# Moving a 68-step state recurrence from GpSimd to VectorE in a hybrid decode step on Trainium2

**Profile.** One profiled execution on the slowest core, in us unless ns is written; L12 is line 12 of the kernel. 1 busy time (PEld: TensorE's weight loads), 2 busy tenths in 40 slices (PEclk: granted clock), 3 DMA queues, 4 the chain that ended last, 5 costly groups with the idle time before them and its releaser, 6 DMA issues.

```text
span 1074.3 us, 15993 instructions; the slowest of 8 cores (1062.6 to 1074.3 us)
## 1 busy us (share of the span) xinstructions
PE 1018.6 (95%) x6202; PEld 695.2 (65%) x6202; DVE 776.8 (72%) x988; ACT 607.5 (57%) x741; POOL 311.3 (29%) x509
## 2 busy tenths in 40 slices
PE   6999999999999999899888998999999999999998
PEld 4899999999788886455544564544444444444444
DVE  6866778545765548667555987877788888877876
ACT  6413344323443537556844777676666776766665
POOL 2684440465998888421220000000000000000000
PEclk9999999999999999999998999999999999999999
DMA  8422130222655659999997999999999999999996
GB/s 276 142 101 67 52 138 21 90 79 99 219 197 178 211 199 309 281 330 334 327 338 234 328 332 336 326 338 329 332 333 328 336 331 335 332 331 334 329 340 205
DMA packets 75595, 270.63 MB, mean 252 GB/s; under 512 B 10156, under 2 KB 10324, under 8 KB 74812
## 3 DMA queue, kind: packets, MB, share of 16 engines
q1 hardware_dynamic: 69120, 251.12, 70.5%
q0 software_dynamic: 5248, 18.22, 5.3%
q10 hardware_dynamic: 1152, 0.28, 0.1%
HBM read 268.40 MB, written 1.18 MB: 251 GB/s over the span
## 4 chain that ended last, share of the span: by engine, by line
PE 52%; DMA 30%; DVE 11%; ACT 4%; issue 2%; SPq 0%; POOL 0%; POOLq 0%; ACTq 0%; DVEq 0%
PE ps L456 24%; DMA w_raw<-w_up 15%; DMA w_raw<-w_down 10%; PE ps L446 8%; DVE w_lo L432 7%; PE ps L442 7%; PE ps L443 6%; ACT w_hi L424 3%; DMA page<-cache_v,idx 2%; DMA w_raw<-w_gate 2%; PE ps L1189 1%; DMA x_raw<-x_t 1%; DMA w_raw<-w_out 1%; PE ps L1203 1%; PE ps L1462 1%
## 5 line engine op out<-in xcount | busy, mean ns | idle before, releaser
L432 DVE TENSOR_TENSOR w_lo<-w_raw,w_hi 128x1024 fp32r<-128x1024 f32 x464 | 569.4, 1237 | 261.6 <-ACT w_hi L424 255.4
L424 ACT ACTIVATE w_hi<-w_raw 128x1024 fp32r<-128x1024 f32 x464 | 488.8, 1059 | 425.6 <-PE ps L456 140.0
L456 PE MATMUL ps<-xn_hi,w_hi 128*128 128x258 f32 x768 | 161.2, 291 | 9.8 <-ACT xn_hi L850 9.8
L456 PE MATMUL ps<-xn_lo,w_hi 128*128 128x258 f32 x768 | 157.0, 286 | 0.3 <-DVE xn_lo L1660 0.2
L442 PE MATMUL ps<-w_hi,x_hi 128*68 128x512 f32 x352 | 140.3, 399 | 4.6 <-ACT w_hi L424 4.0
L443 PE MATMUL ps<-w_hi,x_lo 128*68 128x512 f32 x352 | 138.5, 393 | 0.0
L456 PEld LDWEIGHTS ps<-xn_hi,w_hi 128*128 128x128 f32 x768 | 121.2, 191 | 12.9 <-issue 10.6
L456 PEld LDWEIGHTS ps<-xn_lo,w_hi 128*128 128x128 f32 x768 | 120.0, 191 | 1.5 <-DVE xn_lo L1660 1.1
L446 PE MATMUL ps<-w_lo,x_hi 128*68 128x512 f32 x352 | 115.3, 409 | 5.7 <-DVE w_lo L432 1.0
L456 PE MATMUL ps<-xn_hi,w_lo 128*128 128x258 f32 x768 | 102.1, 286 | 0.0
L456 PEld LDWEIGHTS ps<-xn_hi,w_lo 128*128 128x128 f32 x768 | 97.6, 192 | 0.8 <-issue 0.8
(11 more groups left out here) (387 smaller groups left out, 1267.8 us busy)
## 6 DMA issues: line engine op xcount, KB each, us to landing
w_raw<-w_up SPq DMA_DIRECT2D x176, 512.0 KB
w_raw<-w_down SPq DMA_DIRECT2D x88, 512.0 KB
w_raw<-w_gate SPq DMA_DIRECT2D x64, 512.0 KB
w_raw<-w_kvu SPq DMA_DIRECT2D x48, 512.0 KB, 4.8
w_raw<-w_out SPq DMA_DIRECT2D x32, 512.0 KB
w_raw<-w_q SPq DMA_DIRECT2D x16, 512.0 KB
w_raw<-w_br_ssm SPq DMA_DIRECT2D x16, 512.0 KB
w_raw<-w_br_att SPq DMA_DIRECT2D x16, 512.0 KB
```

Source lines behind the costliest of these rows:

```text
L424: act.activation(w_hi[hi_slot[n]][:, :], w_raw[s][:, :], ACT.Copy).then_inc(s_hi, 1)
L432: eng.tensor_tensor(w_lo[s][:, :], w_raw[s][:, :], w_hi[hi_slot[n]][:, :].bitcast(F32), ALU.subtract)\
L456: mm = pe.matmul(ps[:, bank + half, 0:HT], w[:, kt * P:(kt + 1) * P], x[:, s * KW + kt, half * HT:(half + 1) * HT], start=first, stop=last ...
```

**Starting point.**

- Time, median of 3 (lowest to highest): 1085.93 us (1083.3 to 1085.97)
- The profiled execution: its time, its span: 1076.12 us, 1074.3 us
- Busy: PE, DVE, ACT, POOL: 95%, 72%, 57%, 29% of the span
- Recurrence on POOL, first to last operation: 273.1 to 429.6 us
- First rest unit on PE: 410.9 us
- PE's waits for K pages, 340 to 600 us: 3.8 us (weight load) and 3.0 us (matmul)
- Mean DMA share and rate, 410 to 440 us, 480 to 500 us: 0.98 and 337 GB/s, 1.00 and 336 GB/s
- Lowest DMA share behind the window steps, 560 to 580 us: 0.73, 234 GB/s

**Computes.**

```python
h_t = abar * h_(t-1) + bbar * u_t          # complex, 4096 states, one step for each token
y   = Re(c * h) + d * u                    # read from every h_t
...
k_past = cache_k[l][page_table]            # 16 pages of 128 rows x 8 heads x 128
s_past = einsum('bqhd,bkhd->bhqk', q, k_past) * scale + decay terms
```

**Patch.** The recurrence helper `next_state` moves from the GpSimd program to the VectorE program, with the same three operations per position, each waited for. VectorE does five positions behind each of the steps 33 to 46, after the `w_lo` work of that step; ahead of the first it waits for the scaled inputs, the decode state and the factors from GpSimd. GpSimd makes the factors, negates the imaginary part of `c_t`, and then goes straight to the first four K gathers, with the same two waits as before. The first K page is used behind rest unit 3 instead of 7 (`DEC_STEP`), each further page two units later as before.

```diff
-DEC_STEP = 7
+H_STEP, H_EACH = 33, 5
+DEC_STEP = 3
...
@@ GpSimd
-            for x, t in [(h_0[:, :, :], OWN_P)] + [(hs[:, :, :, t - 1], t) for t in range(OWN_P + 1, OWN)]:
-                next_state(x, t)
-            for x, t in [(h_run[:, :, :], 0)] + [(hs[:, :, :, t - 1], t) for t in range(1, OWN_P)]:
-                if t == OWN_P - 4:
-
-                    pool.wait_ge(s_used, U_REST)
-                    pool.wait_ge(s_xo, 2)
-                    for i in range(K_RING):
-                        gather(i)
-                next_state(x, t)
-            pool.sem_inc(s_scan, 1)
             pool.wait_ge(s_tab, 64)
             pool.tensor_scalar(c_t[:, :, 1, :], c_t[:, :, 1, :], -1.0, None, ALU.mult).then_inc(s_cneg, 1)
+            pool.sem_inc(s_cneg, 1)
+            pool.wait_ge(s_used, U_REST)
+            pool.wait_ge(s_xo, 2)
+            for i in range(K_RING):
+                gather(i)
             pool.wait_ge(s_kn, HEADS)
             pool.dma_start(a["k_out"], k_t[:, :, PAST:T]).then_inc(s_out, 16)
 
+            pool.wait_ge(s_scan, 1)
...
@@ VectorE
+            def next_state(x, t):
+
+                dve(eng, eng.tensor_tensor(h_prod[:, :, :, :], x.unsqueeze(1).broadcast_to([P, 2, 2, STILES]),
+                                           coef[:, :, :, :], ALU.mult))
+                dve(eng, eng.tensor_tensor(h_t[:, :, :], h_prod[:, :, 0, :], h_prod[:, :, 1, :], ALU.add))
+                dve(eng, eng.tensor_tensor(hs[:, :, :, t], h_t[:, :, :], hs[:, :, :, t], ALU.add))
...
+                if m == H_STEP:
+                    eng.wait_ge(s_hin, KH)
+                    eng.wait_ge(s_const, 80)
+                    eng.wait_ge(s_cneg, 2)
+                if m >= H_STEP:
+                    at_m = H_EACH * (m - H_STEP)
+                    for x, t in positions[at_m:at_m + H_EACH]:
+                        next_state(x, t)
+                    if at_m < len(positions) <= at_m + H_EACH:
+                        eng.sem_inc(s_scan, 1)
```

More of the change, by code:

```diff
@@ L573, in build @@
     s_uz, s_hin, s_scan, s_st, s_cneg = (sem(n) for n in (
-        "u_spread", "bu_scaled", "own_states_ready", "states_gathered", "c_im_negated"))
+        "u_spread", "bu_scaled", "own_states_ready", "states_gathered", "factors_ready_and_c_im_negated"))
     s_cq, s_cqc = sem("c_q_spread"), sem("c_q_copied")
@@ L759, in complex_by @@
                     step(pool, pool.tensor_tensor(out, dst, add, ALU.add))
[L761 to L766, removed]
             e_re, e_im = w_sum[:, 0, :, 0, :], w_sum[:, 1, :, 0, :]
@@ L1397, in sum_y @@
                 pe.wait_ge(s_scan, 1)
-                pe.wait_ge(s_cneg, 1)
+                pe.wait_ge(s_cneg, 2)
                 pe.wait_ge(s_vnew, 1)
@@ L1739, in copy_v @@
                                 ps[:, 6 + h % 2, :].rearrange("p (b n) -> p b n", b=SEQ // P)).then_inc(s_vn, 1)
+            positions = [(h_0[:, :, :], OWN_P)] + [(hs[:, :, :, t - 1], t) for t in range(OWN_P + 1, OWN)] \
+                + [(h_run[:, :, :], 0)] + [(hs[:, :, :, t - 1], t) for t in range(1, OWN_P)]
+            def next_state(x, t):
[3 more added lines that the diff above has]
+                dve(eng, eng.tensor_tensor(hs[:, :, :, t], h_t[:, :, :], hs[:, :, :, t], ALU.add))
             def window_tile(i):
```

**Forecast.** TensorE was taken to bound the window steps and DMA everything from the first rest unit on. About 3 us gained against 2 to 3 us lost gave 1085 us, 8 times in 10 between 1077 and 1096 us.

**Effect.** Run time went up by 2.7%.

The changed kernel takes 1113.7 us (1111.9 to 1115.8) against 1084.6 us (1082.9 to 1086.0) for the kernel before, run beside it: a ratio of 1.0272, 95% interval 1.0256 to 1.0289. It is 29 us slower. Some executions of a kernel are slow ones, in which cores of one die take longer at a lower granted clock; the ratios in this document compare the others alone.

The account below looks back on a forecast made before the run.

Parts of the forecast that it names:

- no change within 0.3%: Whole kernel: the measured time stays within 0.3% of the kernel before; chance 0.38, against faster 0.32 and slower 0.30.
- The price of a position: VectorE, window steps: 0.34 + 2 x 0.22 = 0.77 us a position, 3.9 us for five, 53 us for 68.
- The step that failed first: Window steps: 3.9 us fit VectorE's 6.11 us idle piece per step; TensorE loses at most 2 to 3 us.
- The way to slower that the prediction named: Window steps: VectorE at 29.5 of 30 us; 14 steps each stretching 0.7 us give about 1096 us; slower 0.30.
- The step that failed second: Rest units: DMA full, 0.98 and 337 GB/s; an earlier page is a later weight unit, bytes and time stay.
- The gathers could start only 2.8 us earlier: Start of rest units: first gather at 413.70 us, first rest unit at 410.94 us; only 2.8 us to gain.
- The part behind the rest units: After the rest units: the V ring, behind the DMA dip to 0.73 at 560 us, is untouched.
- TensorE does wait longer for the first page: Rest units: first page asked for four units sooner, so TensorE probably waits longer there; no size given.

**Why the prediction was wrong.**

The prediction said 1085 us, no change within 0.3% as the likeliest. The measured time is 1113.7 us, in two losses that were both argued away. The main causes: about half is VectorE's amount of work behind steps 33 to 39 of the 48 window steps (without the positions there the window stage took 136.7 us, as before, instead of 152.7), and about half is the earlier use of the K pages in the 40 rest units behind them (used four units later, with all else as changed, the kernel took 1097.2 us, and the rest units 105.3 us instead of 119.0).

**The price of a position was too low.** It was put at 0.77 us, from operations of the same size at 339 and 217 ns. The product took 384 ns, the sum 225 ns, and the write into every 68th element 279 ns; with the gaps of a chain in which each operation waits for the one before, a position took 0.98 us, five of them 4.9 us instead of 3.9, and all 67 us instead of 53.

**The step that failed first: that five positions fit into VectorE's idle time of each step, for a loss of 2 to 3 us.** The window stage lost 15.9 us. The prediction took one idle piece of 6.11 us, ahead of one of the last window steps, as the idle time of every step, and the busy share of one stretch of 30 us. The change puts its work into steps 33 to 46, and these are not alike: in steps 33 to 39 stand K's last root (4.1 us), the norm of q (4 us) and the spread of the decode sums, steps 37 and 38 last only 6 us, and the longest idle piece there was 5.12 us. From the end of step 33 to the start of step 41 VectorE was busy 50.4 of 69.5 us before; 35 to 40 positions of 0.98 us in addition are 34 to 39 us, for which 19 us were free. In 58.3 us of steps 41 to 46 it was busy 30.0 us, and there five positions behind each step cost next to nothing: with those alone, TensorE was busy 57.76 of 58 us. The way to slower that the prediction named, VectorE not keeping up in order, is what happened, but not as 0.7 us in each of 14 steps: the loss stood in four steps (34, 35, 40 and 41, longer by 4.2, 1.6, 6.4 and 2.4 us). Placing the positions behind the other work of their step left 13.6 of the 16 us, so most of it is the amount and not the order.

**The step that failed second: that DMA is full in the rest units, so that an earlier page is only a later weight unit and the time stays, but for 3 us gained.** The rest units took 119.0 us instead of 103.2, so 15.8 us were lost. In the last twelve units DMA was no longer full: its share was 0.70, and the next weight loads waited 27.4 us for buffers that TensorE had yet to release. With four pages (2.1 MB) fewer to load the rest units still took 117.5 us. TensorE waited 13.7 us in the slowest core for copies on VectorE, against 0.9 us for pages. A page group needs a score copy before the next group starts; moved four units forward, this copy comes two units behind ScalarE's sigmoid instead of six, and the exp and the sigmoid each have a table load of 1.28 us. In VectorE's order the copy stands behind `w_lo`, the low part of a weight unit, which waits for ScalarE's high part `w_hi`. With the copy ahead of `w_lo` the rest units took 112.6 us, without the table loads 111.3 us, so this chain is shown for 6.4 to 7.7 of the 15.8 us.

The remainder is read from traces and not tested. Behind unit 38 TensorE waits 3.7 us in the slowest core for the copy of the turned prompt probabilities, which stands behind `w_lo` and `w_hi`, and these behind ScalarE's activation of y and its table load: a chain of the same kind. Behind unit 3, where the first page is used, it waits 1.6 us for the decay spread on VectorE, on all eight cores; at the end of unit 9 the rest units are 2.3 us behind those of the kernel before. The longest of the 13.7 us, 6.3 us behind unit 11, goes back to a weight unit that landed 25.8 us after its load was issued, so there a load did set the pace; but unit 11 is as long with the pages used four units later (10.8 us), and the rest units are then only 2.1 us longer than before (105.3 against 103.2 us).

**What the prediction left out: a long wait of TensorE costs more than itself.** In the slowest core the granted clock fell from 1.00 to 0.50 during each of the four longest waits (4.6 and 4.1 us in the window stage, 6.3 and 3.7 us in the rest units), and stayed there behind them; behind a wait of 2.1 us it did not fall. In the window stage TensorE ran 13.7 us at half clock (0 before), in the rest units 20.9 us (6.8 before); half of what was added is lost work, up to 7 us in each stage, nearly as much as the idle time that was added in the rest units (15.0 us instead of 7.4). The Trainium skill's page "TensorE: Matmul & The Clock Gate" (What's actually happening) names two states, 1.2 and 2.4 GHz, the lower one after idling; the traces here agree, with granted clocks of 0.50 and 1.00 and nothing between.

**What held.** The gathers could start only 2.8 us earlier, and they did: 0.1 us behind the first rest unit instead of 2.8. The part behind the rest units did not change (554.2 against 553.2 us). TensorE does wait longer for the first page, but little: 0.7 us in the slowest core and nothing on four of the eight, where no core waited before; over all K pages the slowest core waited 0.9 us instead of 3.0.

**What to carry to other kernels.**

Before work is moved to an engine, add up that engine's busy time step by step over exactly the steps that get the work, and take the price of the operation with its own access pattern; room in the average, or in one quiet step, is not room in the busy ones. When a use is moved earlier, look at what its producer stands behind in its engine's order at the new place: a transfer that is early does not help a copy that is late. And a long wait of TensorE is to be counted with the half clock that follows it.

**What the runs showed of the hardware.**

- Beside the recurrence on GpSimd, `w_lo` of 128x1024 took 1278 ns on average on VectorE (28 of them), and 1219 ns with GpSimd quiet (21 of them); the spread of 512 elements on 8 partitions took 1001 and 671 ns. Before, GpSimd's sum of 128x64 took between 317 and 1311 ns. The Trainium skill's page "SBUF — State Buffer" (SBUF: two separate sides) says that the two engines share a pair of ports that one of them holds for a whole instruction while the other waits; the spread of GpSimd's times fits that, and no run here tests it.
- A change of function on ScalarE took 1.28 us at every table load (17 on each core of the change), with the next operation 0.01 to 0.02 us behind it where that waited for nothing else. The Trainium skill's page "ScalarE activation tables: per-element evaluation and per-set limits" (What a function is on this engine) gives 1283 ns between functions of different sets, and the trace agrees.
- Writing 64 results into every 68th element cost VectorE 279 ns instead of 225 ns for 64 results in a row; the strided operation also reads one of its inputs from there.
- A full DMA share is not one rate: at a share of 0.97 to 0.99, the first stretch of the rest units had 276 GB/s after and 348 GB/s before.
